# Expert weights of a fifth dense tile placed by adding DMAs instead of one-hots, with the adds and the row gathers spread anew

**Trace summary.** One profiled execution on the slowest core, in us unless ns is written; L12 is line 12 of the kernel. 1 busy time (PEld: TensorE's weight loads), 2 busy tenths in 40 slices (PEclk: granted clock), 3 DMA queues, 4 the chain that ended last, 5 costly groups with the idle time before them and its releaser, 6 DMA issues.

```text
span 3390.9 us, 46348 instructions
## 1 busy us (share of the span) xinstructions
PE 3273.0 (97%) x17054; PEld 2749.0 (81%) x17054; DVE 2591.6 (76%) x5319; ACT 1236.2 (36%) x2289; POOL 1562.7 (46%) x969
## 2 busy tenths in 40 slices
PE   8999889999998879999999999999999999999997
PEld 3666367777786769999898999998999999999996
DVE  0222127888887879998999898889899998888866
ACT  1232233333432753333333333333333433333333
POOL 1100000688877338888888888423233332222201
PEclk9999899999999989999999999999999999999998
DMA  9600534676667679999999999999898999998943
GB/s 393 255 21 8 214 133 164 187 187 174 175 172 202 223 281 354 345 359 338 349 356 346 357 355 363 389 354 347 354 367 346 368 368 352 358 350 345 351 162 120
DMA packets 290762, 952.91 MB, mean 281 GB/s; under 512 B 92905, under 2 KB 146281, under 8 KB 231793
## 3 DMA queue, kind: packets, MB, share of 16 engines
q1 hardware_dynamic: 154322, 513.36, 41.2%
q0 software_dynamic: 135936, 436.53, 37.4%
q10 hardware_dynamic: 288, 0.16, 0.0%
HBM read 888.70 MB, written 61.24 MB: 280 GB/s over the span
## 4 chain that ended last, share of the span: by engine, by line
PE 54%; DVE 6%; DMA 2%; issue 1%; ACT 0%; SPq 0%; DVEq 0%; ACTq 0%
PE bank L1655 27%; PE bank L1669 27%; DMA work<-in_u 2%; DVE ring L1782 1%; DVE acc L1799 1%; DVE uL L1968 1%; DVE vL L1963 1%; DVE ga L1995 0%; DVE cL L1960 0%; ACT uR L1742 0%; DVE slots L1904 0%; DMA work<-x_scratch 0%; ACT vR L1734 0%; DVE st L1928 0%; DVE slots L1925 0%
## 5 line engine op out<-in xcount | busy, mean ns | idle before, releaser
L1616 POOL DMA_INDIRECT ring<-in_uv,slots x384 | 582.4, 1517 | 796.9 <-DVE carry L1799 684.6
L161 POOL DMA_INDIRECT g_cells<-slots x384 | 701.1, 1826 | 366.5 <-DVE slots L1381 248.1
L1655 PE MATMUL bank<-hR,uR 128*128 128x384 f32 x2048 | 688.3, 336 | 20.6 <-DVE uL L1968 20.6
L1655 PE MATMUL bank<-hR,uL 128*128 128x384 f32 x2048 | 687.9, 336 | 0.0
L1655 PE MATMUL bank<-hL,uR 128*128 128x384 f32 x2048 | 686.5, 335 | 0.0
L1728 ACT ACTIVATE cR<-ga 128x384 fp32r<-128x384 f32 x256 | 134.6, 526 | 946.5 <-PE bank L1669 664.5
L1669 PE MATMUL bank<-vR,cR 128*128 128x512 f32 x1536 | 477.5, 392 | 0.7 <-DVE slots L1904 0.7
L1669 PE MATMUL bank<-vR,cL 128*128 128x512 f32 x1536 | 476.0, 391 | 0.0
L1669 PE MATMUL bank<-vL,cR 128*128 128x512 f32 x1536 | 475.7, 391 | 0.0
L1782 DVE CUSTOM_DVE_ANT_0 ring<-ring,slots 128x1024 f32<-128x1024 f32 x384 | 467.8, 1256 | 0.0
L1655 PEld LDWEIGHTS bank<-hR,uR 128*128 128x128 f32 x2048 | 385.1, 188 | 33.1 <-DVE uL L1968 23.2
(11 more groups left out here) (292 smaller groups left out, 4114.4 us busy)
## 6 DMA issues: line engine op xcount, KB each, us to landing
work<-in_u SPq DMA_DIRECT2D x256, 512.0 KB
work<-in_v SPq DMA_DIRECT2D x256, 512.0 KB
work<-in_w_pq SPq DMA_DIRECT2D x36, 2048.0 KB
work<-in_w_o SPq DMA_DIRECT2D x18, 2048.0 KB
g_cells<-work POOLq DMA_DIRECT2D x32, 768.0 KB, 7.1
work<-g_blocks SPq DMA_DIRECT2D x32, 768.0 KB
work<-g_cells SPq DMA_DIRECT2D x32, 768.0 KB
work<-in_w_mod SPq DMA_DIRECT2D x8, 2048.0 KB
```

The lines of the kernel that those rows point to most:

```text
L161: pool.indirect_dma_start(out=cells_of(g_dram, i), out_offset=bass.IndirectOffsetOnAxis(ap=slots[:, i, D + k:D + k + 1].bitcast(U32), axis=0),
L1616: pool.indirect_dma_start(out=ring[:, k % R, :], out_offset=None, in_=a["uv"], in_offset=bass.IndirectOffsetOnAxis(ap=ids[:, k // P, k % P ...
L1655: mm = pe.matmul(A[t][:, 0:CW], w[:, t, k, :], h[:, k, :], start=(k == 0 and w is uR and h is hR), stop=(k == DK - 1 and w is uL))
```

**Starting point.**

| what | before |
|---|---|
| device time, median of 3 | 3396.53 us |
| span of the profiled execution | 3390.9 us |
| granted clock of TensorE, mean | 0.987 |
| TensorE busy | 3273.0 us (97%) |
| VectorE busy | 2591.6 us (76%) |
| GpSimd busy | 1562.7 us (46%) |
| ScalarE busy | 1236.2 us (36%) |
| adding DMAs (line 161), GpSimd | 384 to one grid and 128 to the other |
| row gathers (line 1616), GpSimd | 384, 582.4 us |
| first matmul of the experts | at 1230.6 us |

**Reference program.**

```python
q = (hf @ w_pq).reshape(T, PEER_HEADS, 2, PEER_HALF)
s = jnp.einsum('thsd,hskd->thsk', q, sub_keys)
s_top, i_top = lax.top_k(s, PEER_TOPK)               # 16 of 128 keys, two halves, 8 heads
...
f_s, f_pos = lax.top_k(cand_s, PEER_TOPK)            # 16 pairs for each head
ids = jnp.take_along_axis(cand_i, f_pos, axis=-1)    # 128 experts for each token
g = jax.nn.softmax(f_s.astype(jnp.float32), axis=-1).astype(h.dtype)
...
    u = jnp.take(u_tab, eb, axis=0)
    a = jax.nn.gelu(jnp.einsum('tkd,td->tk', u, xb), approximate=False)
    vv = jnp.take(v_tab, eb, axis=0)
    return jnp.einsum('tk,tkd->td', wb * a, vv)
```

**Change tried.** Tile 5's and 4's one-hots go, tile 2 alone is built from one-hots (16 units instead of 32). The tiles 0, 1, 3, 4 and 5 are added: 40 groups instead of 32, 19 of them in the middle block and 21 in the first sweep. The first sweep now takes tiles 0, 1, 2 and the second 3, 4, 5. The order of the groups, the number of adds at each step (4, 2 or 3 instead of 4 or 2) and the steps with a pair of gathers (15 of 20 in the first sweep instead of 16) are new. The two chunks of the second gate's modulation weights get a buffer each instead of one after the other in the same, and the first expert rows are loaded after the first chunk is used. The blocks' first grid is zeroed for two tiles instead of one.

```diff
-DENSE = ((3, 4, 5), (0, 1, 2))
+DENSE = ((0, 1, 2), (3, 4, 5))
-EARLY = 16
-RATE = (2, 4)
-DMA_TILES = (3, 0, 1, 2)
-ONE_HOT = (4, 5)
-ROWS_AT = 13
-ZB = DENSE[0].index(DMA_TILES[0]) * P // TB
+EARLY = 19
+DMA_TILES = (0, 1, 3, 4, 5)
+FIRST = tuple(d for d, i in enumerate(DMA_TILES) if i in DENSE[0])
+SECOND = tuple(d for d, i in enumerate(DMA_TILES) if i in DENSE[1])
+ONE_HOT = (2,)
+ROWS_AT = 14
-GROUPS = list(in_turn((1, 1, 2, 1, 2, 3, 2, 0, 3, 0, 0, 0, 0, 0, 0, 0,
-                       1, 2, 3, 1, 2, 3, 1, 2, 3, 1, 2, 3, 1, 3, 2, 3)))
+GROUPS = list(in_turn((0, 0, 1, 0, 1, 0, 1, 0, 1, 0, 1, 2, 0, 1, 2, 0, 1, 2, 1,
+                       2, 3, 2, 4, 2, 3, 2, 4, 2, 3, 4, 3, 4, 3, 4, 3, 4, 3, 4, 3, 4)))
...
-                for b in range(P // TB):
+                for b in range(len(FIRST) * P // TB):
...
-                sp.wait_ge(w_mm, W["query", LAST, 3] + 1)
-                sp.dma_start(wr[:, 1, :], a["w_mod2"][6, :, :]).then_inc(wr_in[1], 16)
+                for ch in (6, 7):
+                    sp.wait_ge(w_mm, W["query", LAST, ch - 4] + 1)
+                    sp.dma_start(wr[:, ch - 6, :], a["w_mod2"][ch, :, :]).then_inc(wr_in[ch - 6], 16)
+                sp.wait_ge(w_mm, W["score", LAST, 3] + 1)
+                for k in range(2):
+                    sp.dma_start(mrow[2:3, k, :], a["b_row"][6 + k:7 + k, :]).then_inc(row_in[k], 16)
+                sp.wait_ge(w_mm, W["mod", 6] + 1)
                 for k in range(2):
                     sp.dma_start(work[:, k * D:(k + 1) * D].rearrange("p (k c) -> p k c", k=DK),
                                  a["u"][k, :, :, :]).then_inc(first_in[k], 16)
                     sp.dma_start(work[:, (2 + k) * D:(3 + k) * D], a["v"][k, :, :]).then_inc(first_in[2 + k], 16)
-                    if b == 3:
-                        sp.wait_ge(w_mm, W["mod", 6] + 1)
-                        sp.dma_start(wr[:, 1, :], a["w_mod2"][7, :, :]).then_inc(wr_in[1], 16)
...
+                    if n == NSLOT - 1:
+                        for k in range(DK):
+                            gate_part(6, k)
                     for x in slot_units[n]:
                         scatter(x)
+                use(6)
+                second(6)
                 for j, x in enumerate(rest_units):
                     scatter(x)
-                    for ch in (6, 7):
-                        at = PART_AT[ch]
-                        if at <= j < at + DK:
-                            gate_part(ch, j - at)
-                        if j == at + DK + 1:
-                            use(ch)
-                            second(ch)
+                    if j < DK // 2:
+                        gate_part(7, 2 * j)
+                        gate_part(7, 2 * j + 1)
+                    if j == DK // 2 + 1:
+                        use(7)
+                        second(7)
...
-    PAIR = [(g * 4) // 5 if (g * 4) // 5 != ((g - 1) * 4) // 5 else None for g in range(GT)]
-    PAIR = [b if b is None or b < NK // 2 else None for b in PAIR]
+    paired = [g % 20 not in (1, 6, 9, 11, 16) if g < NEt else g % 5 != 1 for g in range(GT)]
+    PAIR = [sum(paired[:g]) if paired[g] and sum(paired[:g]) < NK // 2 else None for g in range(GT)]
-    STARTED = [0, *itertools.accumulate(RATE[p is None] for p in PAIR)]
+    STARTED = [0, *itertools.accumulate(4 if b is None else 2 + b % 2 for b in PAIR)]
...
                             if m == 0:
-                                sp.wait_ge(placed[0], PAIRS * 16)
+                                for d in FIRST:
+                                    sp.wait_ge(placed[d], PAIRS * 16)
...
                             if m == 0:
-                                for d in range(1, 1 + CT):
+                                for d in SECOND:
                                     sp.wait_ge(placed[d], PAIRS * 16)
```

More of the change, by code:

```diff
@@ L284, in _ @@
                         ks = slice(part * NKEY // 4, (part + 1) * NKEY // 4)
-                        pool.dma_start(g_dram[0][ZB + b, :, ks, :].rearrange("p k t -> p (k t)"),
+                        pool.dma_start(g_dram[0][b, :, ks, :].rearrange("p k t -> p (k t)"),
                                        zero[:, 0:NKEY // 4 * TB]).then_inc(zeroed[part], 16)
                 for k in range(4):
-                    pool.wait_ge(zeroed[k], (NZ // 4 + P // TB) * 16)
+                    pool.wait_ge(zeroed[k], (NZ // 4 + len(FIRST) * P // TB) * 16)
             def rotate(dve, out, ps, heads):
@@ L705, in middle @@
         rest_units = range(placed_units, len(ONE_HOT) * NU)
-        PART_AT = {6: 2, 7: 14}
         wr_in = [sem(f"b_wr{k}") for k in range(2)]
@@ L775, in _ @@
                     sp.dma_start(work[:, (2 + k) * D:(3 + k) * D], a["v"][k, :, :]).then_inc(first_in[2 + k], 16)
-                sp.wait_ge(w_mm, W["score", LAST, 3] + 1)
-                for k in range(2):
-                    sp.dma_start(mrow[2:3, k, :], a["b_row"][6 + k:7 + k, :]).then_inc(row_in[k], 16)
                 for b in range(len(ONE_HOT) * P // TB):
@@ L781, in _ @@
                     sp.dma_start(g_dram[0][AT + b, :, :, :], stage[:, b % 2, :, :]).then_inc(st_out[b % 2], 16)
-                    if b == 3:
-                        sp.wait_ge(w_mm, W["mod", 6] + 1)
-                        sp.dma_start(wr[:, 1, :], a["w_mod2"][7, :, :]).then_inc(wr_in[1], 16)
-                for ch in (6, 7):
[L786 to L789, removed]
+                    if b == len(ONE_HOT) * P // TB - 2:
+                        for ch in (6, 7):
+                            sp.wait_ge(*emptied("use", ch))
+                            sp.wait_ge(*emptied("use2", ch))
+                        for m in range(2):
+                            sp.dma_start(gate_dram[m, :, :], gl[:, m, :]).then_inc(gate_out, 16)
                 for k in range(2):
@@ L832, in gate_part @@
                     if k == 0:
-                        pe.wait_ge(wr_in[1], (len(WEIGHTS) // 2 + ch - 5) * 16)
+                        pe.wait_ge(wr_in[ch - 6], (len(WEIGHTS) // 2 + 1) * 16)
                         bank("mod", ch)
-                    mm = pe.matmul(PS[6 + W["mod", ch] % 2][0:2, :], silu[:, k, :], wr[:, 1, k * 512:(k + 1) * 512],
-                                   start=(k == 0), stop=(k == DK - 1))
+                    mm = pe.matmul(PS[6 + W["mod", ch] % 2][0:2, :], silu[:, k, :],
+                                   wr[:, ch - 6, k * 512:(k + 1) * 512], start=(k == 0), stop=(k == DK - 1))
                     if k == DK - 1:
@@ L1211, in _ @@
                             ids_row(d)
+                    if n == NSLOT - 1:
+                        row(6)
                     for x in slot_units[n]:
@@ L1216, in _ @@
                     weighted(x)
[L1217 to L1221, removed]
+                    if j == 0:
+                        use(6)
+                    if j == DK // 2:
+                        row(7)
+                    if j == DK // 2 + 2:
+                        use(7)
                 staged(len(ONE_HOT) * NU - 1)
@@ L1371, in decode @@
                             ch.step(dve.tensor_scalar(cell0[:, CT:CT + 1], token[:, 1:2], float(NE * TB),
-                                                      float(ZB * NE * TB), ALU.mult, ALU.add))
+                                                      float(DENSE[0].index(i) * NE * P), ALU.mult, ALU.add))
                             ch.step(dve.tensor_tensor(cell0[:, CT:CT + 1], cell0[:, CT:CT + 1], token[:, 2:3], ALU.add))
@@ L1479, in experts @@
         eqw = eq[:, 0:HS, :, :].rearrange("p (h w) k s -> p h w k s", w=2)
-        free_rows = [slots[:, i, D:] for i in (3, 4, 5)]
+        free_rows = [slots[:, i, D:] for i in DENSE[0]]
         top = free_rows[0].rearrange("p (l k) -> p l k", l=HS)
@@ L1503, in experts @@
         nm = sb(c, "nm2", [P, 1])
-        gate_1 = slots[:, 2:6, D:]
+        gate_1 = slots[:, 0:4, D:]
         ids = slots[:, STILES[0]:STILES[0] + NS, D:D + PAIRS].bitcast(U32)
@@ L1586, in _ @@
                         if g == NEt - 13:
-                            sp.wait_ge(placed[3], PAIRS * 16)
+                            sp.wait_ge(placed[DMA_TILES.index(3)], PAIRS * 16)
                         dst, src = ROWS[(g - NEt + 30) // 5]
@@ L1803, in best_8 @@
                     if g == 0:
-                        dve.wait_ge(placed[0], PAIRS * 16)
+                        for d in FIRST:
+                            dve.wait_ge(placed[d], PAIRS * 16)
                     sl4 = range(4 * g, 4 * g + 4)
```

**Estimate beforehand.** The prediction took GpSimd's adds to end the middle block and GpSimd to pass TensorE's pace in the first sweep. 3396.5 - 12 (block) + 40 (first sweep) + 2 (closing norms) = about 3426 us, 8 times in 10 between 3384 and 3452.

**After the run.** Slower: a run takes 2.1% more time than it did.

| | before | after |
|---|---|---|
| device time, median of 4 runs each | 3394.75 us | 3467.89 us |
| ratio, 95% interval | | 1.0213 [1.0199, 1.0227] |
| span of the profiled execution | 3390.9 us | 3460.2 us |
| middle block over, next block opens | 1224.5 us | 1210.0 us |
| first sweep, from the split of its tiles to the split of the second's | 1226.0 to 2291.2 = 1065.2 us | 1211.5 to 2356.5 = 1145.0 us |

The kernel became 2.1% slower. Of the 69.3 us between the two spans the block gave back 14.4, the first sweep cost 79.8 more, and the rest 4.

What follows compares the result with a forecast made beforehand.

Steps and rivals of the forecast that it cites:

- The block: End of the middle block: GpSimd's 48 more adds end it near 1212 us; gain about 12 us, not 44.
- GpSimd's sum: First sweep: GpSimd's adds and gathers go from 8.25 to about 9.1 us a step, over TensorE's 8.44.
- the 418 us of GpSimd in the window before: First sweep before: 203 instructions with 355.3 us, and 0.3 us of issue behind each, make 418 of 426 us.
- from GpSimd's sum to the loss: First sweep: 77 us over TensorE's pace in 117 steps, partly hidden, leaves 40 us lost.
- TensorE's own pace: First sweep: TensorE sets the pace, about 8.44 us a step.
- The lookahead of the ring: First sweep: the gathers' ring hides about 23 us of GpSimd's 77 us excess.
- waits that shrink when VectorE idles: First sweep: shrinking waits hide some more of GpSimd's excess, no separate size given, leaving 40 us lost.
- The second sweep: Pairs of gathers end at step 247 instead of 239, beside the closing norms: 2 us lost.
- The way out that did not come: First sweep: adds shorten to 1.55 us, TensorE's 8.44 us stays, the block's 12 us remain: 3385 us; faster 0.22.
- Rivals that fell: First sweep: among them, the DMA engines set it, with 80 more DMAs of 128 small packets; no chance given.

**Why the direction was right and the size wrong.**

**The cause.** The 80 adding DMAs more in the first sweep (336 instead of 256) overfill GpSimd, which also issues the row gathers. The sweep took 1145.0 us instead of 1065.2. With those 80 adds left out and all else as changed but for the number of adds at each step, it took 1060.9 and the kernel 3385.7 us, against 3467.9 with them and 3394.8 before. With 80 fillers in their place that move no data (six iotas each) the kernel took 3451.8 us, and with three iotas each, too short to overfill GpSimd, 3394.5: it is GpSimd's time, not the transfers. The gathers come late, VectorE waits for them (103.8 us in the sweep), and TensorE for the splits of the u rows that VectorE makes (51.0 us).

**The block: near, by two misses that cancel.** The prediction gave 12 us of gain, not the 44 that 16 one-hot units less suggest, because GpSimd's adds become the block's end near 1212 us (its own terms, 1143 + 97 - 25, make 1215). The mechanism was right: with 48 adds fewer in the block it opened the experts another 20 us earlier. The adds ended at 1203.8, some 8 us sooner than forecast, but the next block opened 6 us after the last of them, for which the prediction had no term. The experts opened 14.4 us earlier than before, and 9 to 12 us in the profiles of the four other runs with this block unaltered. Nor were the one-hots worth 44 us: without those 48 adds the block ended with the one-hots' store at 1190, 34 us earlier than before, not near 1175.

**GpSimd's sum: near.** It was put at 9.1 us a step; 1056.9 us in 117 steps are 9.03. The parts were off in opposite ways: an add took 2.01 us instead of 1.895 (2.31 with its gap), a gather 1.31 instead of some 1.5. The 1.895 came from 200 us of the trace before; over all 256 adds of that sweep it was 1.94. Of the smaller terms, the 418 us of GpSimd in the window before should be 416.

**The step that failed: from GpSimd's sum to the loss.** "I count 40 us lost"; it was 80, and the range ended at 3452 us, 16 us under the measured median of 3467.9. Three terms made that:
- TensorE's own pace was put at 8.44 us a step, which is the span from the experts' start to the end divided by 256, with the start and the closing norms in it. The first sweep's own 1065.2 us in 128 steps are 8.32 each. Over 117 steps that is 14 us more of excess: 1057 - 974 = 83 us, where the prediction had 77.
- The lookahead of the ring (six buffers of gathered rows) was to hide 23 us. It hid about 3: of 83 us of excess the sweep lost 80, and 84 against the 1060.9 us without the 80 adds. VectorE waited for a gather already before 1400 us, less than 190 us into the sweep, and from then to its end.
- Some 14 us more were to be hidden by "waits that shrink when VectorE idles". GpSimd's waits for VectorE did shrink, from 21.4 us (in 852 us before) to 3.9 (in 1058 after), but the 9.1 us a step were busy time and issue alone, with no wait in them, so nothing came off. Nor did GpSimd's instructions get much shorter as a whole: gathers went from 1.48 to 1.31 us and adds from 1.94 to 2.01.

14 + 20 + 14, less 8 for the 9.03 instead of 9.1, are the 40 us missing.

**The second sweep: roughly.** 2 us were put down for pairs that end at step 247 beside the closing norms; from the second split to the end it took 4 us more, and 4 to 9 more in the other runs of the changed kernel. Whether the pairs make it is open.

**The way out that did not come.** Adds at 1.55 us, and 3385 us in all, was the strongest other side. In the middle block an add takes 1.54 us once VectorE is idle, but in the sweep VectorE is never idle for long (8.9 us at most): the median was 1.97. The Trainium skill, "SBUF — State Buffer", section "Who interferes with whom", says that a VectorE instruction with two SBUF inputs contends with a GpSimd instruction that reads SBUF. If an adding DMA counts as one that reads SBUF, which no run here separates, the sweep's dots, adds and splits lengthen GpSimd's adds, and these traces agree as far as they go: from 1180 us on, with VectorE done, every add of the block took 1.54 us, and between 1174 and 1180, beside VectorE's one-hots, two took 2.36 and 2.44. In the changed kernel's sweep the 18 adds with VectorE idle throughout took 1.54 to 1.61 us, and the 204 that had two-input VectorE instructions beside them for 95% of their time or more took 2.16 on average, though the shortest of them took 1.54 too.

**Rivals that fell.** The DMA engines were less busy in the slower sweep (0.94 for 1.01), and the run with 80 adding DMAs fewer but their time filled was slow as well. The Trainium skill, "Perfetto Trace Analysis", section "DMA Instruction — SWDGE (GPSIMD)", puts the end of such an instruction's profiled span at the last descriptor written, not at the landing. The trace before agrees: in the middle block GpSimd waited six times, 26.7 us in all, for the landing of adds whose own span was over. TensorE's granted clock was 0.97 on average over the sweep, a mean between its levels of 1.2 and 2.4 GHz: from 2050 to 2100 us it was 0.90, with TensorE busy for 42.12 of the 50 us, and from 1800 to 1850 us it was 1.00, with TensorE busy throughout. In ten of the eleven places of the sweep where the clock fell, TensorE had just waited 1.9 to 5.6 us for its splits. Matmuls at the lower clock are part of how the loss shows on TensorE (28 of the 80 us), but I take the clock for a consequence: without the 80 adds it is 1.00, and the sweep is GpSimd's span and 90 to 92 us in four different runs, at a clock of 0.96 to 0.99. No run changed the clock alone.

**What to carry to other kernels.**

An engine that is off the critical path has a capacity too: before moving work to it, sum its instructions with the gap behind each over the stage that receives them, and compare with the pace of the engine that sets it, read from that stage alone and not from a longer span divided by its steps. GpSimd was at 98% of the sweep here before the change, busy time and issue together, with TensorE at 99.6%, and its busy share of the whole kernel, 46%, said nothing of it. Once a helper that feeds the others in order is over the pace, count its whole excess as lost, and let a ring of buffers hide no more than a trace has shown. When such a change is tried, leave the moved work out once: that gives the largest gain to be had (here 11.5 us, 0.3%), and a filler of the same length tells the engine's time from the transfers'; check the filler's length in its trace first.

**What the runs showed of the hardware.**

- An adding DMA of 128 cells of 4 bytes costs GpSimd 1.54 us and 0.30 us of issue with nothing beside it, 2.01 on average and 0.30 in the sweep. With 64 cells the median went from 1.970 to 1.815 us: the count of cells is the small part. I had not expected the fixed part to be so large.
- A DMA share of 1.0 was no limit: before, the sweep ran at a DMA share of 1.01 to 1.02 with TensorE at its pace, and with 80 adds fewer at 0.99 to 1.01 with TensorE busy for all of the 426 us of the window.
- A 1 MB gather costs GpSimd less than a 512-byte add: 1.31 us against 2.01 in the same stretch. VectorE's work beside them is not the reason: where VectorE was idle throughout, 22 gathers took 0.98 us on average and 18 adds 1.57. Why is left open.
